# Layer 0's modulation pairs alone between the attention stages, and eight of layer 1's pairs between the convolution pieces

**Trace summary.** How to read it: one execution, slowest core, us unless ns; L and a number is a source line. 1 busy time by engine, 2 the same in 40 slices (tenths; PEclk the granted TensorE clock), 3 DMA queues, 4 the chain that set the end, 5 groups by cost and what they waited for, 6 DMA issues and landing times.

```text
span 2888.1 us, 26622 instructions
## 1 busy us (share of the span) xinstructions
PE 2243.1 (78%) x6928; PEld 1161.7 (40%) x6928; DVE 1704.3 (59%) x4313; ACT 952.0 (33%) x2754; POOL 1005.7 (35%) x772
## 2 busy tenths in 40 slices
PE   5765597788688887887888789968855977878886
PEld 3524453355234453443322244436643633222222
DVE  1654569846676657679544454444446698455555
ACT  1111134442454334344333333322101344333333
POOL 0000134433233334444434334510001444666664
PEclk7767799899899899999999999979877999999999
DMA  6344399989788989999999999942333999999997
GB/s 237 144 161 153 122 425 409 416 338 350 269 316 352 362 308 384 408 413 405 422 427 426 427 418 425 425 198 85 117 109 143 405 385 415 423 427 427 428 427 328
DMA packets 137170, 957.29 MB, mean 331 GB/s; under 512 B 17097, under 2 KB 17609, under 8 KB 23249
## 3 DMA queue, kind: packets, MB, share of 16 engines
q0 software_dynamic: 110592, 805.36, 68.0%
q1 hardware_dynamic: 26464, 150.61, 13.9%
HBM read 954.76 MB, written 1.15 MB: 331 GB/s over the span
## 4 chain that ended last, share of the span: by engine, by line
PE 24%; DMA 16%; DVE 14%; issue 5%; POOL 5%; ACT 3%; POOLq 0%; DVEq 0%; ACTq 0%; SPq 0%
DMA ring<-in_uv,rows_idx 16%; PE expert_sum L854 12%; PE bank L723 11%; POOL ring L699 5%; DVE ring L1465 4%; ACT diag L1041 1%; DVE stats L1150 1%; DVE arena L1436 1%; PE bank L731 1%; DVE arena L1439 1%; DVE arena L1441 1%; ACT wexp L1038 1%; ACT L952 0%; DMA rows<-mod_d 0%; ACT gel L1036 0%
## 5 line engine op out<-in xcount | busy, mean ns | idle before, releaser
L854 PE MATMUL expert_sum<-ring,diag 128*128 128x512 f32 x3072 | 1498.2, 632 | 441.5 <-ACT diag L1041 425.5
L699 POOL DMA_INDIRECT ring<-in_uv,rows_idx x768 | 1005.5, 1309 | 1853.8 <-PE expert_sum L854 801.1
L1465 DVE CUSTOM_DVE_ANT_0 ring<-ring,h 128x1024 f32<-128x1024 f32 x768 | 924.4, 1223 | 582.9 <-DMA ring<-in_uv,rows_idx 573.6
L854 PEld LDWEIGHTS expert_sum<-ring,diag 128*128 128x128 f32 x3072 | 576.1, 198 | 1324.9 <-ACT diag L1041 716.1
L1036 ACT ACTIVATE gel<-dots 128x1 f32<-128x1 f32 x768 | 154.3, 201 | 1118.8 <-DVE dots L1465 1118.1
L1041 ACT ACTIVATE diag<-con,wexp 128x128 f32<-128x128 f32 x768 | 308.3, 401 | 25.1
L723 PE MATMUL bank<-ht,w 128*128 128x256 f32 x1216 | 277.0, 388 | 4.2 <-issue 1.9
L723 PEld LDWEIGHTS bank<-ht,w 128*128 128x128 f32 x1216 | 236.2, 195 | 48.3 <-issue 16.2
L1038 ACT ACTIVATE wexp<-gel,gates 128x1 f32<-128x1 f32 x768 | 226.1, 294 | 43.0
L723 PE MATMUL bank<-w,ht 128*128 128x256 f32 x960 | 212.7, 382 | 2.6 <-ACT ht L1015 1.5
L723 PEld LDWEIGHTS bank<-w,ht 128*128 128x128 f32 x960 | 184.0, 192 | 34.6 <-issue 9.9
(11 more groups left out here) (153 smaller groups left out, 1291.0 us busy)
## 6 DMA issues: line engine op xcount, KB each, us to landing
w<-in_w_mod SPq DMA_DIRECT2D x48, 1024.0 KB, 8.7
w<-in_w_q SPq DMA_DIRECT2D x24, 1024.0 KB, 4.9
w<-in_ml_w_in SPq DMA_DIRECT2D x18, 1024.0 KB, 5.5
w<-in_ab_w_in SPq DMA_DIRECT2D x14, 1024.0 KB, 5.5
ring<-in_uv,rows_idx POOLq DMA_INDIRECT x768, 11.9
w<-in_ab_w_out SPq DMA_DIRECT2D x8, 1024.0 KB, 6.5
rows<-mod_d SPq DMA_DIRECT2D x14, 512.0 KB, 6.0
w<-in_ml_w_out SPq DMA_DIRECT2D x4, 1024.0 KB, 4.9
```

The costliest lines, as they stand in the source:

```text
L699: pool.indirect_dma_start(out=ring[:, j % RING, :], out_offset=None, in_=a[f"uv{l}"][:, :], in_offset=bass.IndirectOffsetOnAxis(ap=rows_id ...
L854: mm = pe.matmul(expert_sum[:, c * 512:(c + 1) * 512], diag[:, j % NDIAG, :], ring[:, j, D + c * 512:D + (c + 1) * 512], start=(first and ...
L1465: dve.tensor_tensor_reduce(out=r, in0=r, in1=h[:, t, :], scale=1.0, scalar=0.0, op0=ALU.mult, op1=ALU.add, accum_out=dots[:, b:b + 1]).the ...
```

**Starting point.**

| | before |
|---|---|
| median time | 2893.83 us |
| profiled execution, its own time | 2889.99 us |
| its span | 2888.1 us |
| TensorE busy (share of the span) | 2243.1 us (78%) |
| VectorE busy | 1704.3 us (59%) |
| ScalarE busy | 952.0 us (33%) |
| GpSimd busy | 1005.7 us (35%) |
| read from HBM | 954.76 MB |
| of the chain that ended last: TensorE, DMA, VectorE | 24%, 16%, 14% |

**Reference program.**

```python
for i in range(DEPTH):                      # DEPTH = 2
    mod_l = (jax.nn.silu(c) @ w_mod[i] + b_mod[i])[:, None, :]
    mod_c = (jax.nn.silu(c_ctx) @ w_mod[i] + b_mod[i])[None, None, :]
    sh1l, sc1l, g1l, sh2l, sc2l, g2l = jnp.split(mod_l, N_MOD, axis=-1)
    sh1c, sc1c, g1c, sh2c, sc2c, g2c = jnp.split(mod_c, N_MOD, axis=-1)
    hl, hc = modulate(x, sh1l, sc1l), modulate(ctx, sh1c, sc1c)
    if i % 2 == 0:
        yc, yl = mixer_conv_gqa(hc, hl, ...)    # convolution beside attention
    else:
        yc, yl = mixer_mlstm(hc, hl, ...)
    x = layer_norm(ALPHA * x + g1l * yl, ln1_g[i], ln1_b[i])
    x = layer_norm(ALPHA * x + g2l * peer(modulate(x, sh2l, sc2l), ..., peer_u[i], peer_v[i]), ...)
    # the same for ctx with the c rows, where a later layer needs it
```

**Change tried.** Layer 0's pairs 4 to 11 go one by one between the score and value stages of the context's four attention stages, where no pair stood; before, they stood ahead of the rotary stages (4 and 5), after the attention (6 and 7) and between the convolution pieces (8 to 11). Ahead of each of the convolution's last eight pieces now stands one of layer 1's pairs 0 to 7. Layer 1's pairs 8 to 11 stay between the slots. Layer 1's first two thirds use partitions 32 and 33 of the ring for their sums and are stored to HBM ahead of the first gather, for which the gather queue waits.

```diff
@@ -74,12 +74,25 @@
     return int(st[0][len(kind(st[0])):])
 
 
-def mod_pairs(l, ks):
-
-    return [st for k in ks for st in [("mod", l, k)] + [("msum", l, k - 1)] * (k > 0 and (l, k) != (0, 4))]
+MODS_AHEAD = 8
+MOD_ORDER = [(0, k) for k in range(MODS)] + [(1, k) for k in range(MODS)]
+
+
+def mod_pairs(upto):
+
+    made = len(mod_pairs.done)
+    out = []
+    for i in range(made, upto):
+        out.append(("mod", *MOD_ORDER[i]))
+        if i not in (0, 4):
+            out.append(("msum", *MOD_ORDER[i - 1]))
+        mod_pairs.done.append(i)
+    return out
 
 
 def order():
+
+    mod_pairs.done = []
 
     def parts(name, n, l, s):
         return [(f"{name}{i}", l, s) for i in range(n)]
@@ -106,18 +119,23 @@
             o += pieces[6] + pieces[7]
         else:
 
-            mods = [mod_pairs(0, ks) for ks in ((4, 5), (6, 7), (8,), (9, 10), (11,))]
-            o = ready + [st for pair in zip(pieces[:3], qs) for st in pair[0] + [pair[1]]] + pieces[3] + mods[0] + rope
-            o += [st for pair in heads for st in pair]
+            o = ready + [st for pair in zip(pieces[:3], qs) for st in pair[0] + [pair[1]]] + pieces[3] + rope
             for c in range(4):
-                o += mods[1 + c] + pieces[4 + c]
-            o += [("msum", 0, MODS - 1)]
-        return o + [("chanc", 0, s), ("chans", 0, s), ("chan", 0, s)] + parts("merge", 4, 0, s) + norm("post", 0, s) + norm("y", 0, s) + router(0, s)[:8]
+                for k in range(2):
+                    o += [heads[c][k]] + mod_pairs(5 + 2 * c + k)
+            for i, st in enumerate(conv[8:]):
+                o += mod_pairs(MODS + 1 + i) + [st]
+            o += [("msum", 1, MODS_AHEAD - 1)]
+        o += [("chanc", 0, s), ("chans", 0, s), ("chan", 0, s)]
+        tail = norm("post", 0, s) + norm("y", 0, s)
+        if s:
+            return o + parts("merge", 4, 0, s) + tail + router(0, s)[:8]
+        return o + parts("merge", 4, 0, s) + tail + router(0, s)[:8]
 
     def picks(t):
         return [(f"pick{x}{k}", t // 4, t) for k in range(4) for x in "ab"]
 
-    walk = mod_pairs(0, (0, 1)) + [("norm", 0, 0)] + mod_pairs(0, (2, 3)) + [("msum", 0, 3)] + mixer0(0) + picks(0)[:4] + [("begin", 0, 0)]
+    walk = mod_pairs(2) + [("norm", 0, 0)] + mod_pairs(4) + [("msum", 0, 3)] + mixer0(0) + picks(0)[:4] + [("begin", 0, 0)]
     at = 0
 
     def gathers(n):
@@ -149,7 +167,7 @@
     spread(mixer0(1) + picks(2)[:4], 2 * E - 84 - 22)
     gathers(22)
     first_gathers(0, 1, 2)
-    spread([st for k in range(MODS) for st in [("msum", 1, k - 1)] * (k > 0) + [("mod", 1, k)]] + [("msum", 1, MODS - 1)] + norm("x", 1, 0)
+    spread([st for k in range(MODS_AHEAD, MODS) for st in [("mod", 1, k)] + [("msum", 1, k - 1)] * (k > MODS_AHEAD)] + [("msum", 1, MODS - 1)] + norm("x", 1, 0)
            + parts("mk", 2, 1, 0) + parts("mv", 4, 1, 0) + [("mg", 1, 0)], 2 * E - 84 - 12)
     gathers(12)
 
@@ -371,7 +389,10 @@
 
         ident = con[:, C_ID:C_ID + P]
 
-        bms = (ring_all[0:2, 0:6 * D], arena[0:2, 0:6 * D])
+        def mod_part(l, part):
+
+            lo = 32 * l
+            return (arena if (l, part) == (1, 2) else ring_all)[lo:lo + 2, (part if (l, part) != (1, 2) else 0) * 2 * D:][:, 0:2 * D]
 
         sg = cut(1024).rearrange("p (c n) -> p c n", c=CC)
         ut = sg.rearrange("p c n -> p (c n)").rearrange("p (t n) -> p t n", t=NS)
@@ -423,6 +444,9 @@
         normg = cut(1024)
         tri = cut(3 * P).rearrange("p (m n) -> p m n", m=3)
         mparts = (ring_all[:, 10 * D:11 * D].rearrange("p (k n) -> p k n", k=2), arena[:, AREA - 1408:AREA - 384].rearrange("p (k n) -> p k n", k=2))
+
+        def mod_sums(l, k):
+            return mparts[(l, k) >= (1, MODS_AHEAD)][:, k % 2, :]
         STD = {"two": (0, 2), "one": (2, 3), "close": (3, 4), "rope": (8, 18)}
         og = h[:, 0:2, :]
         hh = h[:, 2:4, :]
@@ -529,8 +553,7 @@
 
                 for k in range(4 * part, 4 * part + 4):
                     job_drained(sp, J["msum", l, k])
-                src = bms[l][:, part * 2 * D:(part + 1) * 2 * D]
-                sp.dma_start(a["mod_d"][l, :, part * 2 * D:(part + 1) * 2 * D], src).then_inc(loads["modstore"], 16)
+                sp.dma_start(a["mod_d"][l, :, part * 2 * D:(part + 1) * 2 * D], mod_part(l, part)).then_inc(loads["modstore"], 16)
 
             def free_rows(st):
 
@@ -545,17 +568,22 @@
 
             def mod(st):
                 _, l, k = st
-                if l == 1 and k == 0:
-                    for i in range(NW):
+                late = (l, k) == (1, MODS_AHEAD)
+                if late:
+                    for i in range(2 * k, 2 * k + NW):
                         unit(a["w_mod"][1], i * UW)
                     sp.wait_ge(eid_ready, 16)
-                    sp.dma_start(bms[1], a["b_mod"][1].partition_broadcast(2)).then_inc(loads["bmod"], 16)
+                    sp.dma_start(mod_part(1, 2), a["b_mod"][1, 4 * D:6 * D].partition_broadcast(2)).then_inc(loads["bmod"], 16)
                     everywhere(a["ml_b_in"][1024:3088], mlb, "mlb")
-                if l == 1 and k in (5, 9):
-                    store_mod(1, k // 4 - 1)
+                ahead = NW if l == 0 else 2 * MODS_AHEAD + NW if k >= MODS_AHEAD else 0
                 for i in range(2 * k, 2 * k + 2):
-                    if i >= NW:
+                    if i >= ahead:
                         unit(a["w_mod"][l], i * UW)
+
+            def merges_done(st):
+                if st == ("rx1", 0, 0):
+                    store_mod(1, 0)
+                    store_mod(1, 1)
 
             def ln1(st):
                 _, l, t = st
@@ -665,7 +693,8 @@
                 load_unit(a["ml_w_gates"])
 
             sp.dma_start(cvec[:, :, :], a["cvec"]).then_inc(loads["cvec"], 16)
-            sp.dma_start(bms[0], a["b_mod"][0].partition_broadcast(2)).then_inc(loads["bmod"], 16)
+            sp.dma_start(ring_all[0:2, 0:6 * D], a["b_mod"][0].partition_broadcast(2)).then_inc(loads["bmod"], 16)
+            sp.dma_start(ring_all[32:34, 0:4 * D], a["b_mod"][1, 0:4 * D].partition_broadcast(2)).then_inc(loads["bmod"], 16)
             for k in range(NW):
                 unit(a["w_mod"][0], UW * k)
             for t in range(TILES):
@@ -673,7 +702,7 @@
             sp.dma_start(con[:, :], a["con"]).then_inc(loads["con"], 16)
             sp.dma_start(col[:, :], a["col"]).then_inc(loads["con"], 16)
 
-            walk_all({"mod": mod, "xn": ln1, "gate": gate, "val": val, "q": q, "kv": kv, "chanc": chan, "merge": merge,
+            walk_all({"mod": mod, "rx": merges_done, "xn": ln1, "gate": gate, "val": val, "q": q, "kv": kv, "chanc": chan, "merge": merge,
                       "posts": post, "ys": ln2, "r": router, "mq": mlstm_in(0), "mk": mlstm_in(512),
                       "mv": mlstm_in(1024), "mo": mlstm_in(2048), "gatesum": gatesum, "mg": mg}, lambda q, k: None)
             for n in range(2):
@@ -690,6 +719,7 @@
                 if p in (0, 4):
 
                     pool.wait_ge(eid_ready, 4 * p + 2)
+                    pool.wait_ge(loads["modstore"], 80)
                 with pool.Fori(0, GPT // 2) as i:
                     for j in range(2 * RING):
                         pool.wait_ge(slots_free, p * E + i * 2 * RING + j + 1)
@@ -753,8 +783,8 @@
 
             def msum(st):
                 job_drained(pe, J["mod", st[1], st[2]])
-                n = J[st]
-                group(n, bank(n)[0:2, :], [(con[:, C_SUM:C_SUM + 2], mparts[st[1]][:, st[2] % 2, :])])
+                n, lo = J[st], 32 * st[1]
+                group(n, bank(n)[lo:lo + 2, :], [(con[:, C_SUM:C_SUM + 2], mod_sums(st[1], st[2]))])
 
             h_tiles = [0]
 
@@ -965,9 +995,10 @@
                     copy_out(J[st] + j, ht[:, 4 * j:4 * j + 4, i * P:(i + 1) * P], four(bank(J[st] + j)[:, :]))
 
             def mod(st):
-                if st[2] >= 2:
-                    job_done(act, J["msum", st[1], st[2] - 2])
-                copy_out(J[st], mparts[st[1]][:, st[2] % 2, :], bank(J[st])[:, :])
+                at = MOD_ORDER.index(st[1:])
+                if at >= 2:
+                    job_done(act, J["msum", *MOD_ORDER[at - 2]])
+                copy_out(J[st], mod_sums(st[1], st[2]), bank(J[st])[:, :])
 
             def gate(st):
                 for c in range(2 * part(st), 2 * part(st) + 2):
@@ -1193,12 +1224,12 @@
 
             def msum(st):
                 _, l, k = st
-                bm, lo = bms[l], 2 * k * UW
-                if k == 0:
-                    loaded("bmod", 1)
+                bm, lo = mod_part(l, k // 4), k % 4 * 2 * UW
+                if (l, k) in ((0, 0), (1, MODS_AHEAD)):
+                    loaded("bmod", 2 - l)
                 n = J[st]
                 job_done(dve, n)
-                drains(dve.tensor_tensor(bm[:, lo:lo + 2 * UW], bank(n)[0:2, :], bm[:, lo:lo + 2 * UW], ALU.add), n)
+                drains(dve.tensor_tensor(bm[:, lo:lo + 2 * UW], bank(n)[32 * l:32 * l + 2, :], bm[:, lo:lo + 2 * UW], ALU.add), n)
 
```

**After the run.** Change in run time: -0.33%.

The changed kernel took 2882.26 us (median of 20 runs, 2874.99 to 2891.35) against 2891.63 us for the kernel before in the same sessions. The ratio is 0.9967 with a 95% interval of 0.9957 to 0.9976: about 9 us faster, by the interval between 7 and 12 us.

The account below looks back on a forecast made before the run. The prediction took DMA to bound the stretch between the slots and a chain to bound the context's mixer. 39.6 us saved less 19 added gave about 21 us gained: 2873 us, range 2858 to 2887.

Parts of the forecast that it names:

- The gain between the slots: Between layer 0's last two tiles' slots: eight pairs leave full DMA, 16.8 MB at 424 GB/s, saving 39.6 us, counted in full.
- The price of a pair: In the context's mixer: a pair streaming behind another takes 7.0 us, so eight more are about 56 us of stream.
- what the attention hides: In the context's attention, 44 us empty of DMA: 37 us of the added stream taken as hidden, 19 us as added.
- a longer chain: In the attention: each stage's second pair stands between values and the next scores and lengthens that chain; no separate size.
- The clock term: In the attention: a TensorE clock that stays higher softens part of the 19 us added; no separate size.
- late release of the weight buffers: In the pair stream: the next unit is asked for only once a buffer is released, so a pair takes 7.0 us.

**Why the prediction was right, and where it was off.**

**The main cause of the outcome.** The eight pairs of layer 1 are 16.8 MB that left a stretch in which the DMA engines are full, and came into a mixer that is a chain and whose DMA had been idle for 44 us. Leaving gave 38.7 us (from the first gather to the end, 2540.5 us before and 2501.8 after); coming in cost 32.5 us (first gather at 347.6 and at 380.1 us). The kernel gained the small difference, 6.2 us in these two executions and 9 us by the timed runs.

**The gain between the slots was right.** It was forecast as 39.6 us, from 16.8 MB at 424 GB/s; 38.7 were measured. The stretch stayed full without the pairs, with a DMA share of 1.00 at 415 GB/s. In single executions of three further kernels with the same eight pairs moved out, the time from the first gather to the end was 2497.4 to 2504.8 us.

**The price of a pair was about right, and its sum partly by luck.** It was forecast as 7.0 us a pair and 56 us for eight where nothing hides them. With layer 1's eight pairs moved but none in the attention, the stretch from the attention's end to the transposes behind the convolution grew from 44.0 to 95.1 us, which is 6.4 us a pair and 51 for eight. The 7.0 was read between two pairs alone; the five second halves behind the attention in the kernel before came at 6.5 us on average (179.94 to 205.80 us, four steps). The first gather came 55.7 us later, close to the 56 because another 4.5 us had come in ahead of the attention, for which no pair accounts. That kernel was 0.37% slower than before (0.24 to 0.51%), and the one with only layer 0's pairs moved changed the time by a ratio of 1.0013 (1.0001 to 1.0024), so this change is a gain only with both parts.

**The step that was mis-sized is what the attention hides.** The prediction took 37 of the 56 us as hidden and 19 as added; 23 were hidden (first gather at 380.1 us, and at 403.4 with none in the attention) and 32.5 added, which left 9 us of the forecast 21. It named the mechanism, a longer chain, but counted too little for it. The attention grew by 17.8 us (44.0 to 61.8), and the convolution, which the prediction also named, by 16.6 (44.0 to 60.6, with six pairs in it before and eight after). In the attention the prediction saw the pair that stands between values and the next scores; for the other pair, which falls into the time of the softmax, it named no cost. That pair had one: the sum that follows it (of the pair before) stands on VectorE ahead of the normalisation, and VectorE waited 3.18 us for it in one stage, because on TensorE that sum stood behind the whole pair, whose second weight unit came 1.15 us late. The late unit is not all of it: with the first unit of each pair released early, VectorE still waited 1.82 us for the sum in a stage whose pair did not wait at all.

With all sums put behind the values a stage took 14.0 us instead of 17.1, the attention 49.2, and the first gather came 8.1 us earlier. Not all of this can be laid to the sums. The kernel with only layer 0's pairs moved has the same order in the attention as the changed kernel, and took 57.6 us there at a granted clock (share of TensorE's full speed) of 0.89, not 61.8 at 0.80. Here is the busy time of its attention, and then that of the kernel with the sums behind the values:

```profile
126.00:183.00 57.00, 40.75 (x332) 20.64 (x331) 19.12 (x70) 19.33 (x51) 0.00 (x0) 0.89 0.69 259
```

```profile
127.00:176.00 49.00, 38.46 (x329) 20.99 (x330) 18.60 (x69) 19.20 (x52) 0.00 (x0) 0.89 0.71 266
```

At this same clock the place of the sums is worth 8.4 us in the attention (57.6 to 49.2), less the 3.1 us that the convolution took more. The other 4.2 us in the attention went with the clock, and whether the new order raised it is not shown. So of the 13.5 us that the prediction missed, some 5 to 8 are the place of the sums.

**Part of the rest is two pairs that had been cheap where they stood.** Even with the sums behind, 31 us are hidden (first gather at 372.1 us) and not 37. In the kernel before, two pairs ran ahead of the rotary stages, beside a convolution piece that kept VectorE busy (107.3 to 113.1 us). The prediction counted eight more pairs of stream and left out these two, which moved into the attention as well. Here are the last products ahead of them and the first transposes behind them on TensorE, in the kernel before and in the changed one:

```profile
84.28 20.88 PE L723 MATMUL bank<-w,ht 128*128 128x256 f32 x96
...
121.61 1.11 PE L731 MATMUL bank<-con,arena 128*128 128x128 f32 x4 [4.88 <-DVE arena L1275]
```

```profile
86.30 20.88 PE L753 MATMUL bank<-w,ht 128*128 128x256 f32 x96
119.38 1.12 PE L761 MATMUL bank<-con,arena 128*128 128x128 f32 x4 [12.20 <-DVE arena L1306]
```

Without the two pairs it is 12.2 us from one to the other, where it was 16.5: leaving there gave 4.3 us for both, and where nothing hides a pair it costs 6.4. The products themselves ended 2.0 us later in the changed kernel, before any pair that moved; the kernel with only layer 0's pairs moved has the order of the kernel before up to there and ended them 1.8 us later, so this is as much as single executions differ. How much of the missing time each of these makes up was not isolated.

**The clock term was right in its direction.** The granted clock in the attention rose from 0.50, the lower level of 1.2 GHz throughout, to 0.80, a mean over both levels, and a stage's eight score matmuls took 1.99 us instead of 3.78; this gives back 1.8 us in each of three stages. The rows are of the kernel before and of the changed one:

```profile
149.96 3.78 PE L723 MATMUL bank<-kt,arena 64*128 64x256 f32 x8
```

```profile
157.04 1.99 PE L753 MATMUL bank<-kt,arena 64*128 64x256 f32 x8
```

Ahead of these scores TensorE had idled 2.54 and 0.78 us and then run the values in the kernel before; in the changed one a pair and a sum stand between the values and the scores. The Trainium skill's page "TensorE: Matmul & The Clock Gate", section "Part 1: The HAM clock gate", says that an idle engine gets 1.2 GHz and a busy one 2.4 GHz; the trace agrees, as the scores took half the time where the pair keeps the engine busy ahead of them.

**Why pairs have this pace.** The prediction put the 7.0 us down to late release of the weight buffers. With the first unit of each pair released after its own matmuls the pace went from 6.5 to 6.0 us, and that kernel was 0.6% faster than the one before the change (0.43 to 0.85%). So release is one part of the pace and not the whole. The same 2.1 MB at the gathers' 424 GB/s would take 4.9 us, but the rows show the weight units slower than the gathers for each busy share: 320 GB/s at a DMA share of 0.87 with early release and 298 at 0.80 without, against 424 at 1.01. By an estimate from the first of these rows, full engines would move units at 368 GB/s, a pair in 5.7 us, so most of the 6.0 us is the transfers themselves. Why units move more slowly than gathers stays open.

**What to carry to other kernels.**

In this kernel the time in which the DMA was idle was not free to fill, because the engines take their work in order: an inserted load brings its compute and its small follow-up work, and each of these stands in a queue ahead of something on the chain. Before counting an idle stretch as cover, go through each engine's order and ask what now stands directly ahead of the chain's next step, and whether its input can be late. And this move from a full stretch to an empty one was two terms with nearly equal sizes and opposite signs, 38.7 and 32.5 us: measure them apart, at an event between them such as the first gather, and spend the effort on the less certain one.

**What the runs showed of the hardware.**

Added work made work beside it faster: with pairs between the stages, the same eight score matmuls took 1.99 us at the higher clock against 3.78 at the lower. The clock did not follow from the order of the stages alone: with the same order in the attention its mean there was 0.80 in one kernel and 0.89 in another. And weight units of 1 MB, streamed through three buffers, moved at 298 GB/s with a DMA share of 0.80 in the changed kernel, and at 320 GB/s with 0.87 when released early; the gathers reached 424 GB/s at a share of 1.01 on the same engines.

```profile
core 0: us, PE busy (x) PEld busy (x) DVE busy (x) ACT busy (x) POOL busy (x), PEclk, DMA share, GB/s
...
179.00:235.00 56.00, 37.33 (x310) 12.96 (x308) 30.82 (x71) 5.76 (x10) 0.00 (x0) 0.79 0.87 320
```

This is the busy time by stretch of the kernel with early release, from the last values to the transposes behind the convolution: the share rose with the rate, but even there the three buffers did not fill the engines.
